# A down projection in seven quarter products instead of eight, for four of five token tiles

## What was changed

In 16 of the 22 channel tiles, and for the four latent token tiles, the product is made in four steps of two by two blocks (256 tokens, 256 channels, 512 columns) by seven block products in place of eight (Winograd's form of Strassen's product). The block sums of weights (`T1` to `T4`) and of activations (in place in `ff`) are formed on VectorE ahead of the split. The context token tile and the other six channel tiles (pairs `P0`, `P1` for the two halves of columns) are multiplied as before. The order of steps is A, B with P1 between, D and C alternating, then P0; snapshots of PSUM and recombinations stand behind the last T1, B11, T2, P1, B12 and T3. The three last blocks (P0) are run token tile by token tile, each followed by its norm and store. The items' operands are split up to three items ahead of their product.

```diff
+NS = 4
+PLAIN_PAIRS = [0] + list(range(4 * NS + 2, FK, 2))
+
+
+def down_steps():
+
+    last = len(PLAIN_PAIRS) - 1
+    order = [("A", s) for s in range(NS)]
+    p = 0
+    for s in range(NS):
+        order.append(("B", s))
+        for _ in range((last - p + NS - 2 - s) // (NS - 1 - s) if s < NS - 1 else 1):
+            order.append(("P1", p))
+            p += 1
+    order.append(("D", 0))
+    for s in range(NS - 1):
+        order += [("D", s + 1), ("C", s)]
+    order.append(("C", NS - 1))
+    return order + [("P0", p) for p in range(last + 1)]
+
+
+DOWN_STEPS = down_steps()
+DOWN_KINDS = dict(A=("T1", "B11"), B=("T2", "B22"), D=("B12", "T3"), C=("B21", "T4"), P1=("P1",), P0=("P0",))
+DOWN_ITEMS = [(kind, j, x) for j, (step, x) in enumerate(DOWN_STEPS) for kind in DOWN_KINDS[step]]
+DOWN_TAIL = len(DOWN_ITEMS) - 3
+DOWN_SUMS = [i for i, (kind, _, _) in enumerate(DOWN_ITEMS) if kind[0] == "T"]
+DOWN_ADDS = [j for j, (step, _) in enumerate(DOWN_STEPS) if step in ("A", "B", "D")]
...
+BX, BY, BZ, BT = (0, 1), (2, 3), (5, 6), (7, 4)
+FIRST_HALF, SECOND_HALF, FIFTH = (0, 128), (256, 384), (512,)
+
+
+def down_targets(kind):
+
+    both = lambda banks, columns: list(zip(banks, columns))
+    c0, c1 = [(BT[0], 512)], [(BT[1], 512)]
+    return dict(T1=both(BY, SECOND_HALF), B11=both(BX, FIRST_HALF) + c0,
+                T2=both(BY, FIRST_HALF), B22=both(BZ, SECOND_HALF) + c1,
+                B12=c1, T3=both(BY, SECOND_HALF),
+                B21=both(BX, FIRST_HALF) + c0, T4=both(BZ, SECOND_HALF),
+                P1=both(BZ, FIRST_HALF) + both(BX, SECOND_HALF) + c1,
+                P0=both(BX, FIRST_HALF) + both(BZ, SECOND_HALF) + c0)[kind]
...
             if w == WU - 1:
                 if q == 1:
-                    plan += [("down_start", piece) for piece in FIRST_DOWN[0]]
-                    split_to(d0 + 1)
+                    plan += [("dws", 0), ("dw", 0)]
                 if q == 3:
-                    split_to(d0 + 2)
-                if q == 4:
-                    plan += [("down_start", piece) for piece in FIRST_DOWN[1]]
+                    plan += [("das", 0), ("da", 0), ("dw", 1)]
                 if q == 5:
-                    split_to(d0 + 3)
+                    plan += [("das", 1), ("dws", 2), ("da", 1), ("dw", 2)]
                 if q == 6:
-                    split_to(d0 + 4)
+                    plan.append(("dw", 3))
...
+    started = set()
+    for i, (kind, j, x) in enumerate(DOWN_ITEMS[:DOWN_TAIL]):
+        new = j not in started
+        started.add(j)
+        if new and j + 2 < len(DOWN_STEPS):
+            plan.append(("das", j + 2))
+        if i and i + 3 < len(DOWN_ITEMS):
+            plan.append(("dws", i + 3))
+        if new and j + 2 < len(DOWN_STEPS):
+            plan.append(("da", j + 2))
+        if i and i + 3 < len(DOWN_ITEMS):
+            plan.append(("dw", i + 3))
+        if i == DOWN_TAIL - 1:
+            plan.append(("da", len(DOWN_STEPS) - 1))
+        plan.append(("dp", i))
+        for name in ("T1", "B11", "T2", "P1", "B12", "T3"):
+            if i == last_item(name):
+                plan.append(("dev", name))
+    for t in range(TT):
+        plan.append(("dtile", t))
+        if t:
+            plan.append(("final", t - 1))
+    plan.append(("final", TT - 1))
...
+        tc = at("tc", [P, NS, 1024], R1)
+        (m1s, hs5, yb, xs, y1), _e = chain(
+            R1 + 20480, ("m1s", [P, 2, 512], F32), ("hs5", [P, 2, 512], F32), ("yb", [P, 2, 512], F32),
+            ("xs", [P, 2, 512], F32), ("y1", [P, TT, 512], F32))
...
+        def down_rows(j):
+
+            k1, k2 = down_tiles(*DOWN_STEPS[j])
+            o = 2 * (j % 4)
+            spans = dict(A=((k1, 0, T),), B=((k1, 0, 512), (k2, 512, T)), D=((k1, 256, T),), C=((k2, 0, T),),
+                         P1=((k1, 0, T),), P0=((k1, 0, T),))[DOWN_STEPS[j][0]]
+            return [(ff[:, k:k + 2, c0:c1], h_hi[:, o:o + 2, c0:c1], h_lo[:, o:o + 2, c0:c1]) for k, c0, c1 in spans]
...
+            def load_down(i):
+                if not down_place(i):
+                    return
+                if i >= BLOCKS_HELD:
+                    sp.wait_ge(lo_done, SPLIT0 + i - 2)
+                sp.dma_start(raw[:, down_slot(i), :], a["w_blocks"][STORED_AT[down_place(i)]]).then_inc(raw_in[down_slot(i)], 16)
...
+            def down_hi(i):
+
+                if DOWN_ITEMS[i][0][0] == "T":
+                    act.wait_ge(fs_done, WSUM0 + DOWN_SUMS.index(i) + 1)
                 else:
-                    wait_release(act, BLOCK_OF[UNIT_OF[("down", divmod(o - 2, 6))], 0])
-                act.wait_ge(fff, 4 * ((k0 + kc - 1) // 2))
-                o2 = 4 * (o % 2)
-                for k, n in ((0, kc // 2), (kc // 2, kc - kc // 2)):
-                    nc.scalar.activation(h_hi[:, o2 + k:o2 + k + n, :], ff[:, k0 + k:k0 + k + n, :],
-                                         ACT.Copy).then_inc(ffs_hi, 1)
+                    down_landed(act, i)
+                if i < BLOCKS_HELD:
+                    act.wait_ge(fp_done, U0 + (2, 4, 6, 7)[i])
+                else:
+                    act.wait_ge(gemm_done, GEMM0 + i - BLOCKS_HELD + 1)
+                nc.scalar.activation(w_hi[:, down_slot(i), :], down_source(i), ACT.Copy).then_inc(hi_done, 1)
...
+            def down_event(name):
+
+                if name == "T1":
+                    act.wait_ge(gemm_done, GEMM0 + last_item("T1") + 1)
+                    nc.scalar.activation(hs5[:, :, :], ps[:, BY[0]:BY[1] + 1, :], ACT.Copy).then_inc(fsnap, 1)
+                elif name == "B11":
+                    act.wait_ge(gemm_done, GEMM0 + last_item("B11") + 1)
+                    nc.scalar.activation(m1s[:, :, :], ps[:, BX[0]:BX[1] + 1, :], ACT.Copy).then_inc(fsnap, 1)
+                elif name == "P1":
+                    act.wait_ge(gemm_done, GEMM0 + last_item("P1") + 1)
+                    nc.scalar.activation(xs[:, :, :], ps[:, BX[0]:BX[1] + 1, :], ACT.Copy).then_inc(fsnap, 1)
+                    act.wait_ge(fm, WT + 2)
+                    for t in range(2):
+                        square(y1[:, t, :], 24 + t, z0_sq, t + 1)
...
+            def down_sum(i):
+
+                kind, _, x = DOWN_ITEMS[i]
+                if kind[0] != "T":
+                    return
+                other = i + (1 if kind in ("T1", "T2") else -1)
+                own = raw[:, down_slot(i), :]
+                down_landed(dve, other)
+                v = tc[:, x, :]
+                r = raw[:, down_slot(other), :]
+                if kind == "T1":
+                    down_landed(dve, i)
+                    dve.wait_ge(fp_done, U0 + (3, 5, 7, 7)[x])
+                    ins = nc.vector.tensor_tensor(v, own, r, ALU.subtract)
+                elif kind == "T3":
+                    down_landed(dve, i)
+                    ins = nc.vector.tensor_tensor(own, own, r, ALU.subtract)
+                else:
+                    ins = nc.vector.tensor_tensor(v, r, v, ALU.subtract)
+                ins.then_inc(fs_done, 1)
+
+            def down_add(j):
+
+                step, x = DOWN_STEPS[j]
+                if j not in DOWN_ADDS:
+                    return
+                k1, k2 = down_tiles(step, x)
+                dve.wait_ge(fff, 2 * k2)
+                a11, a21 = [ff[:, k1:k1 + 2, c:c + 256] for c in (0, 256)]
+                a12, a22 = [ff[:, k2:k2 + 2, c:c + 256] for c in (0, 256)]
+                if step == "A":
+                    ins = nc.vector.tensor_tensor(a21, a21, a22, ALU.add)
+                elif step == "B":
+                    link(nc.vector.tensor_tensor(a11, a21, a11, ALU.subtract))
+                    ins = nc.vector.tensor_tensor(a21, a12, a11, ALU.subtract)
+                else:
+                    ins = nc.vector.tensor_tensor(a21, a22, a11, ALU.subtract)
+                ins.then_inc(ts_done, 1)
...
+            def down_lo(i):
+
+                s = down_slot(i)
+                dve.wait_ge(hi_done, SPLIT0 + i + 1)
+                nc.vector.tensor_tensor(w_lo[:, s, :], down_source(i), w_hi[:, s, :].bitcast(F32),
+                                        ALU.subtract).then_inc(lo_done, 1)
+
+            def down_rows_lo(j):
+
+                dve.wait_ge(ffs_hi, j + 1)
+                for rows, hi, lo in down_rows(j):
+                    ins = nc.vector.tensor_tensor(lo, rows, hi.bitcast(F32), ALU.subtract)
+                ins.then_inc(ffs_lo, 1)
...
+            def down_event(name):
+
+                both = ps[:, BY[0]:BY[1] + 1, :]
+                if name == "T2":
+                    dve.wait_ge(gemm_done, GEMM0 + last_item("T2") + 1)
+                    dve.wait_ge(fsnap, SNAP0 + 2)
+                    link(nc.vector.tensor_tensor(yb[:, :, :], both, m1s[:, :, :], ALU.add))
+                    nc.vector.tensor_tensor(hs5[:, :, :], yb[:, :, :], hs5[:, :, :], ALU.subtract).then_inc(fm, 1)
+                elif name == "P1":
+                    dve.wait_ge(gemm_done, GEMM0 + last_item("P1") + 1)
```

(230 more changed lines are left out.)

126 lines of the change are left out of this document (34 added, 92 removed).

## The program it belongs to

```python
def rmsnorm(x, g):
    xf = x.astype(jnp.float32)
    y = xf * lax.rsqrt(jnp.mean(xf * xf, axis=-1, keepdims=True) + EPS)
    return (y * g.astype(jnp.float32)).astype(x.dtype)
...
def trunk_layer(x, cond, P, l, ctx):
    mod = (jax.nn.silu(cond) @ P['w_ada'][l] + P['b_ada'][l]).reshape(cond.shape[0], N_MOD, D_MODEL)
    shift1, scale1, gate1, shift2, scale2, gate2 = (mod[:, i, None, :] for i in range(N_MOD))
    h = rmsnorm(x, P['g_pre_mix'][l]) * (1 + scale1) + shift1
    ...
    x = x + gate1 * rmsnorm(merged @ P['w_out'][l], P['g_post_mix'][l])
    h2 = rmsnorm(x, P['g_pre_ffn'][l]) * (1 + scale2) + shift2
    ff = (jax.nn.silu(h2 @ P['w_ffn_gate'][l]) * (h2 @ P['w_ffn_up'][l])) @ P['w_ffn_down'][l]
    x = x + gate2 * rmsnorm(ff, P['g_post_ffn'][l])
    new_ctx = (k, v, C, n, m) if ctx is None else None
    return x, new_ctx

```

## Where the time went without the edit

| what | value |
|---|---|
| median of 3 runs | 1119.45 us (1118.81 to 1119.93) |
| the profiled execution's own time | 1117.99 us |
| its span in the profile | 1116.2 us |
| TensorE busy | 1095.2 us (98%) |
| VectorE busy | 812.2 us (73%) |
| ScalarE busy | 530.6 us (48%) |
| granted clock of TensorE | 0.998 |

### Its profile

One profiled execution on the slowest core, in us unless ns is written; L12 is line 12 of the kernel. 1 busy time (PEld: TensorE's weight loads), 2 busy tenths in 40 slices (PEclk: granted clock), 3 DMA queues, 4 the chain that ended last, 5 costly groups with the idle time before them and its releaser, 6 DMA issues.

```text
span 1116.2 us, 18505 instructions
## 1 busy us (share of the span) xinstructions
PE 1095.2 (98%) x7088; PEld 1029.1 (92%) x7088; DVE 812.2 (73%) x1446; ACT 530.6 (48%) x1004; POOL 89.8 (8%) x149
## 2 busy tenths in 40 slices
PE   6999999999999999999999999999999999999997
PEld 4799998789999999999999988999999999988886
DVE  5748987869878788886778647999987777633434
ACT  5534453535444336655653248555555555433431
POOL 2052322000000021010000012000000000000002
PEclk9999999999999999999999999999999999999999
DMA  9675662453721203444266345134322332424112
GB/s 367 236 238 162 187 191 75 135 168 99 68 62 40 69 27 100 159 143 152 77 208 218 99 151 170 59 131 145 120 77 77 119 108 77 132 70 175 57 38 95
DMA packets 42918, 141.78 MB, mean 127 GB/s; under 512 B 9392, under 2 KB 10960, under 8 KB 41168
## 3 DMA queue, kind: packets, MB, share of 16 engines
q1 hardware_dynamic: 38752, 131.64, 37.0%
q0 software_dynamic: 4080, 8.97, 2.5%
HBM read 127.93 MB, written 12.60 MB: 126 GB/s over the span
## 4 chain that ended last, share of the span: by engine, by line
PE 67%; DVE 0%; ACT 0%; issue 0%; POOLq 0%; POOL 0%; ACTq 0%
PE ps L2414 22%; PE ps L2415 22%; PE ps L2416 22%; PE ps L2800 0%; PE ps L2773 0%; PE ps L2606 0%; PE ps L2604 0%; ACT h L1674 0%; DVE bo_lo L1790 0%; DVE x L2393 0%; ACT bo_hi L1322 0%; DVE h_lo L2384 0%; ACT yb_junk L1344 0%; DVE x L2397 0%; ACT tmp_sb L1618 0%
## 5 line engine op out<-in xcount | busy, mean ns | idle before, releaser
L2416 PE MATMUL ps<-h_hi,w_lo 128*128 128x320 f32 x880 | 271.9, 309 | 0.0
L2415 PE MATMUL ps<-h_lo,w_hi 128*128 128x320 f32 x688 | 212.6, 309 | 0.0
L2414 PE MATMUL ps<-h_hi,w_hi 128*128 128x320 f32 x624 | 195.5, 313 | 0.1
L2416 PEld LDWEIGHTS ps<-h_hi,w_lo 128*128 128x128 f32 x880 | 165.2, 188 | 0.0
L2414 PE MATMUL ps<-w_hi,h_hi 128*128 128x512 f32 x418 | 164.8, 394 | 0.0
L2416 PE MATMUL ps<-w_hi,h_lo 128*128 128x512 f32 x418 | 162.8, 390 | 0.0
L2415 PE MATMUL ps<-w_lo,h_hi 128*128 128x512 f32 x418 | 162.8, 389 | 0.0
L2415 PEld LDWEIGHTS ps<-h_lo,w_hi 128*128 128x128 f32 x688 | 129.2, 188 | 0.1
L1699 DVE TENSOR_TENSOR w_lo<-raw,w_hi 128x1024 fp32r<-128x1024 f32 x85 | 102.6, 1221 | 32.3 <-ACT w_hi L1239 31.3
L1239 ACT ACTIVATE w_hi<-raw 128x1024 fp32r<-128x1024 f32 x85 | 88.3, 1054 | 69.3 <-PE ps L2416 62.9
L2414 PE MATMUL ps<-h_hi,w_lo 128*128 128x320 f32 x384 | 119.1, 310 | 0.0
(11 more groups left out here) (314 smaller groups left out, 2126.4 us busy)
## 6 DMA issues: line engine op xcount, KB each, us to landing
raw<-in_w_blocks SPq DMA_DIRECT2D x182, 512.0 KB, 3.9
ada<-in_w_first SPq DMA_DIRECT2D x8, 1024.0 KB, 20.0
gdram<-stage SPq DMA_DIRECT2D x8, 640.0 KB, 6.9
gt<-gdram SPq DMA_DIRECT2D x8, 640.0 KB, 4.8
xline<-x SPq DMA_DIRECT2D x5, 512.0 KB, 5.1
x<-xline SPq DMA_DIRECT2D x5, 512.0 KB, 7.7
xt<-in_x_sample SPq DMA_DIRECT2D x4, 512.0 KB, 5.7
condr<-in_cond_rows POOLq DMA_DIRECT2D x2, 1024.0 KB, 7.9
```

The costliest lines, as they stand in the source:

```text
L2414: nc.tensor.matmul(dst, wh, xh, start=first, stop=False, skip_group_check=resumed)
L2415: nc.tensor.matmul(dst, wh, xl, start=False, stop=False, skip_group_check=resumed)
L2416: return nc.tensor.matmul(dst, wl, xh, start=False, stop=last, skip_group_check=resumed)
```

## A guess before measuring

TensorE was taken to bound the changed stage; -10.9 + 1.5 + 5.5 + 2.7 = -1.2 us, about 1118. The point forecast was 1117.5 us, between 1111 and 1123, with chances 0.44 faster, 0.31 same, 0.25 slower.

## Timing with the edit

The edit hardly moved the run time (+0.33%).

| what | before | after |
|---|---|---|
| median | 1119.52 us (1118.16 to 1120.04, 7 runs) | 1123.16 us (1121.42 to 1124.26, 7 runs) |
| the profiled execution's own time, its span | 1117.99 us, 1116.2 us | 1123.38 us, 1121.6 us |
| VectorE busy | 812.2 us | 867.4 us |
| ScalarE busy | 530.6 us | 549.4 us |
| granted clock of TensorE | 0.998 | 0.994 |

The ratio is 1.0033 (95% interval 1.0022 to 1.0044): slower by 3.6 us, with 48 matmuls fewer. The two profiled executions lie further apart, 5.4 us in span.

The account below looks back on a forecast made before the run.

Parts of the forecast that it names:

- The gain on TensorE: Down products on TensorE: 48 of 660 matmuls fall away at 0.2267 us each, 10.9 us on the path that sets the end.
- The stops: TensorE waiting for operands: 1.5 us at the last up-projection unit, 5.5 us until the first T2, 2.7 us after last P1.
- the preparation of a pair: VectorE and ScalarE preparing a T1 and B11 pair: about 8.0 us, where TensorE needs only 6.8 us.
- the term up to the first T2: After the first sum's delay, TensorE stands still for some 5.5 us more until the first T2.
- The clock behind a stop: TensorE's rate after a wait: the prediction had no term for it and counted products at 0.2267 us each.
- The closing chain keeps its length: At the kernel's end, last product, square, scale and store were to take as long as before; no time added.
- The way named as strongest for a slower kernel: VectorE behind in alternating D and C steps: 1 us for each of four pairs, 2 us at drains, about 1124 us.

## Looking back

### Why the prediction was wrong

**The main cause of the outcome.** The change took 10.9 us of matmuls away and put about 9.5 us of stops into the same stretch of TensorE, 3.3 us of products at the lower clock behind two of these stops, and 1.8 us into the end: slower by 3.6 us (1123.16 us against 1119.52). Most of the stops come from the block sums and adds. VectorE makes each ahead of a copy by ScalarE, waits for the copy and only then subtracts, so that the preparation of one pair of products took 8.05 us where TensorE needed 6.8. With the sums and adds left out, and all else kept, the kernel took 1111.55 us, and of the large stops one of 1.5 us was left, behind the last P1, where the drains lie. With all work kept, and each weight sum put where VectorE had been waiting for ScalarE's copy (with four loads issued earlier for it, which were not tried alone), it took 1116.06 us, faster than the kernel before. So the order of the work and its waits, not its amount, turned the gain into a loss.

**The gain on TensorE** was forecast at 48 x 0.2267 = 10.9 us. That held: without the sums the stretch from the last wide unit on became 9.21 us shorter, with one stop of about 1.6 us (its slower first product included) left in it.

**The stops** were forecast at 1.5 us in the last wide unit, 5.5 us up to the first T2 and 2.7 us behind the last P1, 9.7 us in all. Measured were 1.8, 4.4 and 2.6 us, and 0.7 us of small ones, 9.5 in all. This step held, and the 8.0 us forecast for the preparation of a pair with it (8.05). That the totals agree so closely is in part luck: the term up to the first T2 was 1.1 us too high, and the small stops had no term. The point forecast, 1117.5 us, also lay 0.75 us below what its own sum gives, 1119.45 - 1.2 = 1118.25 us.

**The clock behind a stop** is the first step that failed: the sum had no term for it, as if TensorE went on after a wait at the rate it had before. Behind the stops of 2.0 and 2.6 us, 17 products started 0.42 us apart in place of 0.227, with a granted clock of 0.54 (the mean of a stretch most of which lies at 1.2 of 2.4 GHz). That is 3.3 us. With products run in place of these two stops, the ones behind them started 0.23 us apart and the clock stayed at 1.00, with the transfers as busy there as without them. The Trainium skill states, in "TensorE: Matmul & The Clock Gate", section "What's actually happening", that the throttled state is the default and activity releases it. The runs agree: the clock kept its upper level where TensorE was kept at work. Only about 1.0 us of the 3.3 came back on TensorE's path by these added products, because two later waits of 1.1 and 1.2 us, on a snapshot and on a split, had been hidden behind the slow products (the second had been 0.3 us). The kernel took 1121.40 us (ratio 1.0020, interval 1.0011 to 1.0029, beside 1.0022 to 1.0044 without it), so the time alone hardly tells the two apart; the trace does.

**"The closing chain keeps its length"** is the second step that failed: it went from 6.20 to 7.97 us. The prediction named the links of this chain (last product, square, scale, store) and not what else stands among them in VectorE's queue. The scalings of a finished tile now stand behind the next tile's sum and scale, and the last tile thus waits for the 1.4 us of its neighbour. Moving that one pair ahead brought the end to 6.41 us and the kernel to 1121.20 us. Moving all four pairs ahead brought nothing (1123.42 us), since then each tile's chain over three engines, 4.53 us, had to end before the next began.

**The way named as strongest for a slower kernel**, VectorE staying behind in the D and C steps, did not happen: from 1057 to 1095 us TensorE ran without a stop, with VectorE busy for 33.85 of 38 us. The time named for it, 1124 us, lies near the measured one by other causes.

In short, the forecast was 10.9 less 9.7, a small gain; two terms of 3.3 and 1.8 us were missing, and they turn it into the loss that was measured.

### What to carry to other kernels

A multiplication saved on TensorE is worth its time only if the preparations that it adds never let TensorE wait. For each step, add up the chain of the engines that prepare it, with their waits for each other, and not their busy shares; where two in-order engines hand work to and fro, give the engine that waits for a hand-over an independent piece of work, which here, with four loads issued earlier, was worth 7 us at no work saved. When a stop of TensorE is forecast, look in the trace for what its clock does behind such a stop, and when an engine's work is put in a new order, write down what stands in its queue between the last product and the last store.

### What the runs showed of the hardware

Behind stops of 0.7 and 1.7 us TensorE went on at 0.23 us a product from the second product on; behind the stops of 2.0 and 2.6 us in the changed kernel, it ran at 0.42 us a product for 3.4 to 3.7 us. With the preparation reordered, the first four products behind the stop of 2.6 us were still fast (0.23 to 0.34 us) and the eight behind them slow (0.42 us, at a granted clock of 0.50), so that the fall need not come at the first product. And slow products can hide waits: taking 3.3 us of them away gave 1.0 us.
